# Windowed attention: context queries copied right behind their product, key projection moved behind a tile's first unit

### Which function is being tuned?

```python
q, k, v, gate = jnp.split(h @ w_in, [B_WIDTH, B_WIDTH + B_KVW, B_WIDTH + 2 * B_KVW], axis=-1)
q_x = apply_rope_2(q_x, cos[:, None, None, :], sin[:, None, None, :])
k_x = apply_rope_2(k_x, cos[:, None, :], sin[:, None, :])
...
s_band = jnp.einsum('bqhgd,bkhd->bhgqk', qi, kb).astype(jnp.float32) * scale
s_band = jnp.where(mask, s_band, NEG_INF)
s_ctx = jnp.einsum('bqhgd,bkhd->bhgqk', qi, k_c).astype(jnp.float32) * scale
return sink_attend([s_ctx, s_band], [v_c, vb], sink_l)
...
s_cc = jnp.einsum('bqhgd,bkhd->bhgqk', q_c, k_c).astype(jnp.float32) * scale
o_c = sink_attend([s_cc], [v_c], sink_l).reshape(b, hc.shape[1], B_WIDTH)
```

### Which lines change?

The context queries' high part is copied right behind the product, and their low part is put first in the next gap of `push` (`next_gap`). Before, the high part stood in the second gap and the low part in the second or third. The key product moves from the third unit of tiles 0, 2 and 4 to the first, and so ahead of the query product of the same tile; the order of the weights is changed to match.

```diff
--- before.py
+++ after.py
@@ -287,7 +287,7 @@
         return [("list", base, tuple(x[i:i + 8])) for i in range(0, 80, 8)]
 
     tiles = [*range(33), 34, 35, 33, *range(36, 146), *latent_tiles(146), *range(156, 172), 172, 173, ("values", 174, 182), ("values", 175, 183),
-             176, 178, 177, 179, 181, 180, 184, 186, 185, 187, *range(188, 220), *(("blocks", 220, x) for x in (0, 8, 16)), ("long", 0), *(("blocks", 220, x) for x in (28, 40, 56)), ("long", 1),
+             178, 176, 177, 181, 179, 180, 186, 184, 185, 187, *range(188, 220), *(("blocks", 220, x) for x in (0, 8, 16)), ("long", 0), *(("blocks", 220, x) for x in (28, 40, 56)), ("long", 1),
              *(("blocks", 220, x) for x in (64, 80))]
     for x in (0, 1, 0, 1, 0, 1, 0):
         tiles += [("long", 0), ("long", 1)] if x else [("short",)]
@@ -1226,6 +1226,14 @@
                     self.rests.append([])
                 self.rests[n].append(f)
 
+        def next_gap(self, f):
+
+            if self.before is None:
+                f()
+            else:
+                self.rests = self.rests or deque([[]])
+                self.rests[0].insert(0, f)
+
         def begin(self):
             for f in self.first:
                 f()
@@ -1340,11 +1348,10 @@
             def low():
                 stage("stack_lo", ps[:, bank.i, 0:b - a], dst[:, :, a:b], name, bank)
                 banks.drop(bank)
+            high()
             if context:
-                context(high, 1)
-                context(low, 2)
+                context(low)
             else:
-                high()
                 low()
 
     def mla(l, j, enter, with_ctx, att_free):
@@ -1557,7 +1564,7 @@
                 b2["q2", n] = q
                 for i, (a, b) in reversed(list(enumerate(g.groups))):
                     later = lambda f, i, last=1 + n % 2: att.later(f, min(i, 3 - last))
-                    stacked(g, i, Q2[:, q.i, :, :], ("q2" if a == NC_ else "q2c", l, n), (q, free), later, later)
+                    stacked(g, i, Q2[:, q.i, :, :], ("q2" if a == NC_ else "q2c", l, n), (q, free), later, att.next_gap)
             play(tile_stages(KD, H, tH, SEGS, evac, at=att.spare()[0:2], pumps=0))
 
         def attend_tile(tile):
@@ -1576,10 +1583,10 @@
                               "cols": (NC_ + b0 * P, NC_ + (b1 + 1) * P, (b0 + 1 - j) * P), "grp": tile // 2, "segs": SEGS,
                               "free": [q] + ([k] if tile % 2 else []) if end else [],
                               "ptfree": free, "vfree": None, "drops": []})
+                    if qt == 2 and tile % 2 == 0 and tile < 6:
+                        make_k(tile // 2 + 1)
                     if qt == 3 and tile < 7:
                         make_q(tile + 1)
-                    if qt == 4 and tile % 2 == 0 and tile < 6:
-                        make_k(tile // 2 + 1)
             qb.drop(q)
             if tile % 2:
                 kb.drop(k)
```

### Where does the old version spend its time?

One profiled execution on the slowest core, in us unless ns is written; L12 is line 12 of the kernel. 1 busy time (PEld: TensorE's weight loads), 2 busy tenths in 40 slices (PEclk: granted clock), 3 DMA queues, 4 the chain that ended last, 5 costly groups with the idle time before them and its releaser, 6 DMA issues.

```text
span 3083.0 us, 36223 instructions
## 1 busy us (share of the span) xinstructions
PE 2901.7 (94%) x14485; PEld 2340.3 (76%) x14485; DVE 1817.4 (59%) x3295; ACT 1158.3 (38%) x2054; POOL 94.1 (3%) x177
## 2 busy tenths in 40 slices
PE   7999999999999999999998888999998988989997
PEld 5777768778888787888887777888875656877885
DVE  5545568877675476653646556464535767455553
ACT  4234342232223434444534444452312111453443
POOL 0000000100000000000100000020000000000000
PEclk9999999999999999999999999999998998999999
DMA  6222226645453231203210110333312210321102
GB/s 240 89 92 97 71 69 216 246 145 177 151 189 104 96 130 62 65 18 103 92 52 21 31 31 4 127 110 103 120 55 78 66 57 29 121 74 59 41 18 96
DMA packets 109314, 288.79 MB, mean 94 GB/s; under 512 B 18326, under 2 KB 37815, under 8 KB 108888
## 3 DMA queue, kind: packets, MB, share of 16 engines
q1 hardware_dynamic: 97880, 249.05, 24.3%
q0 software_dynamic: 9392, 32.48, 2.9%
q10 hardware_dynamic: 1872, 4.93, 0.4%
HBM read 257.05 MB, written 24.12 MB: 91 GB/s over the span
## 4 chain that ended last, share of the span: by engine, by line
PE 84%; DVE 7%; ACT 6%; issue 1%; DMA 1%; SPq 1%; ACTq 0%; POOL 0%; DVEq 0%; POOLq 0%
PE ps L1877 20%; PE ps L1879 20%; PE ps L1878 20%; PE ps L2125 5%; PE ps L2190 2%; PE ps L1910 2%; PE ps L2164 2%; PE ps L2206 2%; PE ps L2112 2%; ACT pt L2462 2%; PE ps L2153 1%; PE ps L2026 1%; PE ps L2080 1%; PE ps L2082 1%; PE ps L1983 1%
## 5 line engine op out<-in xcount | busy, mean ns | idle before, releaser
L1877 PE MATMUL ps<-hh,whi 128*128 128x256 f32 (+1 forms) x2424 | 915.3, 378 | 25.1 <-DVE hl L2644 12.7
L1878 PE MATMUL ps<-hl,whi 128*128 128x256 f32 (+1 forms) x2424 | 869.9, 359 | 0.0
L1879 PE MATMUL ps<-hh,wlo 128*128 128x256 f32 (+1 forms) x2424 | 869.7, 359 | 0.0
L1877 PEld LDWEIGHTS ps<-hh,whi 128*128 128x128 f32 x2424 | 458.4, 189 | 127.3 <-issue 22.5
L1878 PEld LDWEIGHTS ps<-hl,whi 128*128 128x128 f32 x2424 | 459.5, 190 | 88.4 <-issue 19.2
L1879 PEld LDWEIGHTS ps<-hh,wlo 128*128 128x128 f32 x2424 | 457.9, 189 | 71.0
L2653 DVE TENSOR_TENSOR wlo<-raw,whi 128x1024 fp32r<-128x1024 f32 x249 | 304.1, 1222 | 232.6 <-ACT whi L2269 232.1
L2269 ACT ACTIVATE whi<-raw 128x1024 fp32r<-128x1024 f32 x249 | 262.5, 1055 | 295.4 <-PE ps L1879 242.5
L2125 PE MATMUL ps<-pt,v 128*128 128x256 f32 x768 | 216.2, 405 | 27.4 <-ACT pt L2462 16.3
L2462 ACT ACTIVATE pt<-ps 128x512 f32<-128x512 f32 (+1 forms) x200 | 109.4, 579 | 252.0 <-PE ps L2112 251.6
L2986 DVE TENSOR_REDUCE sm<-ps 128x1 f32<-128x768 f32 (+3 forms) x176 | 129.5, 736 | 89.9 <-PE ps L2082 46.2
(11 more groups left out here) (379 smaller groups left out, 4537.5 us busy)
## 6 DMA issues: line engine op xcount, KB each, us to landing
raw<-in_wall SPq DMA_DIRECT2D x249, 512.0 KB, 4.1
mb<-in_wmod SPq DMA_DIRECT2D x128, 512.0 KB, 3.5
xb<-xpark SPq DMA_DIRECT2D x24, 384.0 KB, 4.6
xpark<-F POOLq DMA_DIRECT2D x32, 256.0 KB, 2.3
upark<-tmp POOLq DMA_DIRECT2D x18, 384.0 KB, 2.7
u<-upark SPq DMA_DIRECT2D x24, 256.0 KB, 2.9
tmp<-tmp SPq DMA_DIRECT2D x80, 64.0 KB, 2.0
early<-in_wm SPq DMA_DIRECT2D x8, 512.0 KB, 5.5
```

The lines of the kernel that those rows point to most:

```text
L1877: e.matmul(out, L[0], R[0], start=start, stop=False)
L1878: e.matmul(out, L[0], R[1], start=False, stop=False)
L1879: return e.matmul(out, L[1], R[0], start=False, stop=stop)
```

### How fast was the old version?

| what | value |
|---|---|
| time, median of 3 | 3085.88 us (3083.22 to 3086.56) |
| profiled execution, time | 3084.84 us |
| its span | 3083.0 us |
| PE busy | 2901.7 us, 94% |
| DVE busy | 1817.4 us, 59% |
| ACT busy | 1158.3 us, 38% |
| chain that ended last: PE, DVE, ACT | 84%, 7%, 6% |

### Faster or slower?

The edit saved 0.77% of the run time.

| what | before | after |
|---|---|---|
| time, median of 4 runs | 3084.55 us | 3060.09 us (3056.96 to 3071.25) |
| ratio, 95% interval | | 0.9923 (0.9906 to 0.9941) |
| span of the profiled execution | 3083.0 us | 3058.8 us |
| PE busy in it | 2901.7 us | 2886.6 us |

The kernel became 0.77% faster, about 24 us. In the profiled execution all of it lies in the attention of the second layer. I measure it from the start of its first score to 1 us past the start of its last unit's score, in every kernel alike. This is the row for before and then for after; the columns are those of the earlier trace rows.

What follows compares the result with a forecast made beforehand. PE was taken to set the pace in the second layer's attention, held up by the softmax chain. The terms 10 + 5 + 5 = 20 us, with 18 us likeliest, gave 3068 us, range 3055 to 3080 us.

Steps and rivals of the forecast that it cites:

- The wait for the output bank goes: In odd tiles the value product no longer waits for the query's low part on DVE: about 10 of 11.1 us.
- The key product covers the waits for the exponentials: Behind a tile's first unit the key product fills the wait for the exponentials: some 5 us in three tiles.
- At its new place the query product covers the key's rope: The key's rope no longer holds up the turn, as the query product follows; with the exponentials' waits, 5 of 9 us counted.
- Waits of 3 to 4 us would come back at the bare end of tiles 0, 2 and 4: Two waits per tile behind the third unit, some 25 us against 15 gained; about 3095 us; slower by over 0.2%: 0.07.
- The waits in all: Sum of the gains expected in the second layer's attention: 10 + 5 + 5 = 20 us, 18 taken as likeliest.
- Nothing counted for the clock: Fewer waits should give back some of PE's clock, 0.93 in the attention; counted at nothing, set against further new waits.

### Why was the prediction right in its time and wrong in its sum?

The main cause: with both parts of the change, TensorE has no wait over 1.4 us left in six of the eight tiles of the second layer's attention, and so its clock stays up almost throughout. Of the 24.1 us that this stretch lost (328.2 to 304.1), 14.1 are PE's busy time, for the same matmuls at a granted clock of 0.99 in place of 0.93, and 10.1 are idle time. The kernel went from 3084.55 to 3060.09 us, ratio 0.9923 (0.9906 to 0.9941). The forecast was 3068 us, in a range of 3055 to 3080: the direction and the range held, but the sum behind it was 20 us of waits and nothing for the clock. Two of its errors cancelled: the waits gave half of what was counted, and the clock, counted at nothing, gave more than the rest. That the time came out so near is luck in that much.

- *The wait for the output bank goes, and about 10 us of idle time with it.* The wait went, as said; its worth was put too high. The value product waited 11.1 us in four tiles for the last reader of a bank, the low part of the context queries on VectorE, and after the change not at all. With the early copies alone, and the key product in its old place, the idle time fell by 7.8 us, as the turns of the softmax weights behind the lost wait had to wait for up to 0.9 us; the busy time fell by 2.8 us, which makes the stretch 10.6 us shorter, at a time ratio of 0.9973 (0.9963 to 0.9983). With only the high part early, the wait stayed 11.1 us and the time did not move: the bank was held by the low part.
- *The key product covers the waits for the exponentials, about 5 us.* This held: 12.1 us became 6.8, with 1.1 us of another wait that was not there before.
- *At its new place the query product covers the key's rope (the rotation of the keys on VectorE), 5 us of gain.* The turns that the rope had held up did come sooner: their waits fell from 13.5 to 9.6 us, and to 6.4 with the key product moved alone. But the cover failed in tiles 2 and 4. The query product does not cover the rope there, it waits for it: it needs the bank of an output that VectorE takes behind the rope, and sat 3.2 us in each of the two tiles, 6.3 us in all. With the key product moved alone the idle time of TensorE was 43.3 us against 43.2 before, and the time ratio 0.9990 (0.9978 to 1.0002). With the rope put one gap later in the changed kernel the 6.3 us went, but the waits for the exponentials rose by 3.7 us and the stretch fell by only 2.0.
- *Waits of 3 to 4 us would come back at the bare end of tiles 0, 2 and 4* (the way to the other side, to 3095 us). They did not: no turn of softmax weights waited more than 0.9 us after the change.
- *The waits in all.* 20 us were expected; idle time fell by 10.1 us (43.2 to 33.1).
- *Nothing counted for the clock.* This term was mis-sized: it is 14.1 us of busy time. The prediction saw the clock at 0.83 over 10 us before the change, and set what would come back of it against new waits, at nothing. The price stands in the trace of before, in the same instruction at both levels: a value product of four matmuls takes 1.91 us behind a 3.22 us wait, and 1.03 us at full clock.

That the clock is a cause and no bystander was shown by filling the waits. In the kernel before, with its order kept and 69 products of zeros put into the long waits, the clock rose to 0.98 and the stretch fell by 10.5 us (the whole time by 3 to 9 us, ratio 0.9980, 0.9970 to 0.9991). In the kernel with the early copies alone, 30 such products took the stretch from 317.6 to 308.0 us and the ratio from 0.9973 to 0.9944 (0.9924 to 0.9964). This is also why the two parts, worth 10.6 and 3.5 us of the stretch alone, gave 24.1 together: each alone left the clock at 0.95, with a long wait in every other tile. For the key product moved alone no such filling was measured. How the gain is split between waits and clock depends on which is taken first: with the clock held at 0.98 by the filler, the rest of the change is worth 317.7 - 304.1 = 13.6 us, more than the clock's 10.5.

The Trainium skill says the same of loops in general: "Whether your matmuls stay warm is determined by **your loop nest**" (TensorE: Matmul & The Clock Gate, Loop structure matters more than you think). The trace agrees for the stretch as a whole: the order of the work alone took it from 0.93 to 0.99 of full speed. For a single wait it does not: behind two waits of 3.2 and 3.1 us in the changed kernel, with the same order of work around them, the clock fell once and once not.

### What carries over to other kernels?

Price a wait on TensorE twice: its own length, and the rows behind it at the fallen clock. The second price is read from the same instruction at both levels, and it is not paid behind every wait. When two waits alternate, taking one away can show little until the other goes too, so measure the parts together before one is dropped. A product moved to a place where it covers one wait brings its follow-up work along: look at what that work now stands ahead of on the engine that releases the banks.

### What did the runs show of the hardware that was not expected?

Neither the length of a wait nor the order of the work around it settled whether the clock fell. In the changed kernel the query product waits twice for the bank of an output that VectorE takes, in tile 2 and in tile 4, with the same instructions ahead of it and behind it. These are its first row in tile 2 and a later one of the same product, and then the two in tile 4:

```profile
1688.91 0.36 PE L1884 MATMUL ps<-hh,whi 128*128 128x256 f32 x1 [3.17 <-DVE F L3039]
1691.89 0.40 PE L1886 MATMUL ps<-hh,wlo 128*128 128x512 f32 x1
```

```profile
1770.95 0.36 PE L1884 MATMUL ps<-hh,whi 128*128 128x256 f32 x1 [3.14 <-DVE F L3039]
1773.30 0.63 PE L1886 MATMUL ps<-hh,wlo 128*128 128x512 f32 x1
```

In tile 2 the granted clock stays at 1.00 up to 1700 us. In tile 4 it is 0.53 from 1773 to 1776 us, close to the level of 1.2 GHz, and 1.00 again behind that. With the key product moved alone, the 3.17 us wait of tile 2 was followed by 0.50 at once, over 3.4 us. A shorter wait, 2.77 us at the end of tile 2 with the context copies early and the key product in its old place, was followed by a value product at 0.50 (2.07 us in place of about 1.1). What decides between such waits is open. In that last kernel, 2.54 us of products of zeros ahead of the turn held the clock at 1.00, and the same value product took 1.13 us.
